# A staged transformer kernel on one core: modulation columns loaded in another order, and VectorE's work reordered at the seams between stages

## The edit

Pairs 2 and 3 of the modulation (the scale) are loaded and multiplied ahead of pairs 0 and 1 (the shift). VectorE copies `x` out of PSUM and squares it, and the root, reciprocal and scaling of the first norm are placed ahead of the shift columns. The constants are loaded in two parts, and eleven or so small loads move from the start into the weight stream. The modulated norms signal every 128x256 tile instead of every second one. Pair 12 moves to the end of the first down-projection, and pair 16 to the end of the mixer's output projection. For `attn` and `mlstm`, VectorE makes `w_lo` of two slabs ahead of `root`, and the scaling of `hT` by the final norm of the first block is spread over later slabs. `wg2g` is made in the attention stage, the two gate products of mLSTM alternate, and three of the four transposes of the output are placed inside the last down-projection, where VectorE makes the squares that ScalarE made.

```diff
     plan = Plan()
     w_in = A["w_in"][0]
-    for p in range(2):
+    for p in (2, 3):
         plan.ada(p, False)
-    for p in range(2):
+    for p in (2, 3):
         plan.group("mod", p)
-        plan.ada(p + 2, False)
-    for p in (2, 3):
+    for p in (0, 1):
+        plan.ada(p, False)
         plan.group("mod", p)
...
+        if 4 in mods:
+            plan.group("mod", mods[4])
...
+    plan.ada(16)
+    plan.group("mod", 16)
...
-ADA = {"f1": ({1: 4, 3: 5, 5: 6, 7: 7, 9: 8}, {0: 9, 1: 10, 2: 11}, {1: 9, 2: 10, 3: 11}),
-       "f2": ({1: 16, 3: 17}, {}, {})}
+ADA = {"f1": ({1: 4, 3: 5, 5: 6, 7: 7, 9: 8}, {0: 9, 1: 10, 2: 11, 3: 12}, {1: 9, 2: 10, 3: 11, 4: 12}),
+       "f2": ({1: 17}, {}, {})}
 PAIRED = ("f1", "f1d", "f2", "f2d", "m0", "m1")
 APART = (4, 5, 6, 7, 8, 9, 10, 11, 12, 16, 17)
+
+
+def turn(p):
+
+    return (p + 2) % 4 if p < 4 else p
...
             for i in range(len(plan.loads)):
                 load(i)
-                if i == 1:
-                    sp.dma_start(cst, A["consts"]).then_inc(s("consts_in"), 16)
-                if i == SLOTS - 1:
+                if i == 0:
+                    sp.dma_start(cst[:, 0:512], A["consts"][:, 0:512]).then_inc(s("consts_in"), 16)
+                if i == 10:
+                    sp.dma_start(cst[:, 512:], A["consts"][:, 512:]).then_inc(s("consts_rest"), 16)
+                if i == 12:
                     wba_in = A["w_in"][0].rearrange("(k p) n -> p k n", p=P)[:, :, 5632:5664]
                     sp.dma_start(wba, wba_in).then_inc(s("wba_in"), 16)
+                if 13 <= i < 17:
+                    j, n = i - 13, ("a_log_fwd", "a_log_bwd", "dt_bias_fwd", "dt_bias_bwd")[i - 13]
+                    sp.dma_start(abc[:, j, :], A[n].broadcast_to([P, HD])).then_inc(s("abc_in"), 16)
+                if 17 <= i < 21:
+                    j, n = i - 17, ("q1", "q2", "k1", "k2")[i - 17]
+                    sp.dma_start(lamv[:, j, :], A[f"attn_lambda_{n}_2"].broadcast_to([P, 64])).then_inc(s("small_in"), 16)
+                if 21 <= i < 23:
+                    sp.dma_start(bif[:, i - 21:i - 20], A[("mlstm_b_i_2", "mlstm_b_f_2")[i - 21]].rearrange("a h -> h a"))\
+                        .then_inc(s("small_in"), 16)
+                if i == 23:
+                    sp.dma_start(wg2, A["mlstm_w_in_2"][0].rearrange("(k p) n -> p k n", p=P)[:, :, 3072:3080])\
+                        .then_inc(s("small_in"), 16)
                 if i == cst2_after:
                     sp.dma_start(cst2, A["consts2"][:, 384:]).then_inc(s("consts2_in"), 16)
...
                 for m in range(2):
                     for kt in ks:
-                        if m == 0 and ready and kt % 2 == 0:
-                            pe.wait_ge(ready[0], ready[1] + (k0 + kt) // 2 + 1)
+                        if m == 0 and ready and kt % ready[2] == 0:
...
@@ -647,7 +670,7 @@
                 half(n, 1, b, hl, False, q == nq - 1, ready)
 
             def u_ready(norm):
-                return s("u_ready"), 4 * SPLIT.index(norm)
+                return s("u_ready"), 8 * SPLIT.index(norm), 1
 
...
                         squares(then, j - 1)
+                if pair:
+                    ada_sums(pair)
                 if then and then not in LATE:
                     squares(then, 3)
+                if pair:
+                    mod_sums(pair)
+
+            def turned_out(c):
+
+                pe.wait_ge(s("hg_ready"), c + 1)
+                for k in (2 * c, 2 * c + 1):
+                    for t in range(2):
+                        mm = pe.transpose(bank(3 + 2 * (k // 4) + t)[:, (k % 4) * P:(k % 4 + 1) * P],
+                                          hg[:, k, t * P:(t + 1) * P], cs("ident"))
+                if c % 2:
+                    mm.then_inc(s("y_T"), 1)
 
             def mlp(name, norm, then):
                 columns(name, 16, U, u_ready(norm), due=norm)
                 for g in range(4):
                     for q in range(4):
-                        slab((name + "d", g, q), (name + "d", g), MIDS, q, 4, (s("mid_ready"), MID[name]))
+                        slab((name + "d", g, q), (name + "d", g), MIDS, q, 4, (s("mid_ready"), MID[name], 2))
                     if g:
                         squares(then, g - 1)
+                    if g and then == "final2":
+                        turned_out(g - 1)
...
-            ada_sums(0)
+            ada_sums(2)
             pe.wait_ge(s("consts_in"), 16)
             pe.wait_ge(s("x_in"), 16)
             for k in range(KD):
                 for t in range(2):
                     mm = pe.transpose(bank(3 + k // 2)[:, (k % 2) * S + t * P:(k % 2) * S + (t + 1) * P],
                                       x_tm[:, t, k * P:(k + 1) * P], cs("ident"))
-            mm.then_inc(s("x_T"), 1)
-            ada_sums(1)
+                if k % 2:
+                    mm.then_inc(s("x_T"), 1)
+            ada_sums(3)
+            for c in range(4):
+                squares("ffn1", c)
             pe.wait_ge(s("params_in"), 16 * NPAR)
             for j, rows in enumerate((ROWS1, ROWS2, ROWS3)):
                 mm = pe.transpose(bank(7)[:, j * P:j * P + rows], prow[0:rows, j, :], cs("ident")[0:rows, 0:rows])
             mm.then_inc(s("prm_T"), 1)
-            mod_sums(0)
-            ada_sums(2)
-            for c in range(4):
-                squares("ffn1", c)
-            mod_sums(1)
-            ada_sums(3)
+            mod_sums(2)
+            mod_sums(3)
             pe.wait_ge(s("bias_in"), 32)
             pe.matmul(bank(6)[0:8, 0:384], relt[0:BUCKETS, :], onehot[0:BUCKETS, :], start=True, stop=True)\
                 .then_inc(s("brow_ps"), 1)
-            mod_sums(2)
-            mod_sums(3)
+            for p in range(2):
+                ada_sums(p)
+                mod_sums(p)
...
+
+            def shifted(name):
+                first = 8 * SPLIT.index(name)
                 shift = {"ffn1": 0, "mix": 3, "ffn2": 6}[name]
-                for c in range(4):
-                    act.wait_ge(s("uf_ready"), first + c + 1)
-                    for k in (2 * c, 2 * c + 1):
-                        op = act.activation(u_hi[:, k, :], uf[:, k, :], ACT.Identity, bias=mod_at(shift)[:, k:k + 1])
-                    op.then_inc(s("u_hi_ready"), 1)
+                for k in range(KD):
+                    if name == "ffn1" and k % 4 == 0:
+                        b, before = plan.bank("mod", k // 4)
+                        act.wait_ge(bank_free[b], before + 1)
+                    act.wait_ge(s("uf_ready"), first + k + 1)
+                    act.activation(u_hi[:, k, :], uf[:, k, :], ACT.Identity, bias=mod_at(shift)[:, k:k + 1])\
+                        .then_inc(s("u_hi_ready"), 1)
 
...
             act.wait_ge(s("cc_set"), 1)
             table(ACT.Sqrt)
-            row_out(0)
-            act.wait_ge(s("x_T"), 1)
-            for b in range(4):
-                act.copy(hT[:, 2 * b:2 * b + 2, :], two(3 + b)).then_inc(s("h_ready"), 1)
-            row_out(1)
             row_out(2)
+            row_out(3)
+            act.wait_ge(s("ss_ready"), 1)
+            act.activation(rms, bank(2)[:, 0:S], ACT.Sqrt, scale=1.0 / D, bias=cc[:, 0:1]).then_inc(s("rms_ready"), 1)
             act.wait_ge(s("brow_ps"), 1)
             link(act.copy(brow, bank(6)[0:8, 0:384]))
             act.dma_start(bias_dram, brow[:, None, :].broadcast_to([8, P, 384])).then_inc(s("brow_out"), 16)
-            row_out(3)
-            act.wait_ge(s("abc_in"), 64)
-            act.wait_ge(s("small_in"), 16 * 7)
+            row_out(0)
+            row_out(1)
             ahead(-1)
...
                 act.activation(lam[:, 2:4], lam[:, 0:2], ACT.Exp).then_inc(s("a_elam"), 1)
                 ahead(plan.slab[("aqkv", 0)])
+                ahead(plan.slab[("aqkv", 1)])
                 norm("attn")
                 act.wait_ge(s("second_ss"), 1)
                 act.activation(mt[:, 1, :], mt[:, 0, :], ACT.Sqrt, scale=1.0 / D, bias=cc[:, 0:1]).then_inc(s("rms2_ready"), 1)
-                for j in range(1, 12):
+                for j in range(2, 12):
                     ahead(plan.slab[("aqkv", j)])
...
                 for j in range(4):
                     ahead(plan.slab[("mqk", j)])
-                    if j == 0:
...
-            def scaled(dst, c, g):
-                for k in (2 * c, 2 * c + 1):
-                    op = dve.scalar_tensor_tensor(dst[:, k, :], hT[:, k, :], g[:, k:k + 1], rstd, mul, mul)
-                return op
-
             def root(name):
                 dve.wait_ge(s("rms_ready"), [n for n in NORMS if not n.startswith("mlp")].index(name) + 1)
                 link(dve.reciprocal(rstd, rms))
 
             def low(name, c):
 
-                dve.wait_ge(s("u_hi_ready"), 4 * SPLIT.index(name) + c + 1)
+                dve.wait_ge(s("u_hi_ready"), 8 * SPLIT.index(name) + 2 * c + 2)
                 g = gain_at(name)
                 for k in (2 * c, 2 * c + 1):
```

(147 more changed lines are left out.)

23 lines of the change are left out of this document (8 added, 15 removed).

## What the kernel has to compute

```python
def first_block(x, c, ...):
    h = x
    c_act = jax.nn.silu(c)
    mod = c_act @ w_ada + b_ada                # 9 vectors of 1,024
    sh1, sc1, g1, sh2, sc2, g2, sh3, sc3, g3 = split(mod, 9)
    u = _modulate(_rmsnorm(h, norm_ffn1), sh1, sc1)      # norm * (1 + sc) + sh
    h = h + 0.5 * g1 * _swiglu(u, w_ffn1_up, w_ffn1_down)
    u = _modulate(_rmsnorm(h, norm_mix), sh2, sc2)
    h = h + g2 * _hybrid_mixer(u, ...)         # gated convolution and delta rule
    u = _modulate(_rmsnorm(h, norm_ffn2), sh3, sc3)
    h = h + 0.5 * g3 * _swiglu(u, w_ffn2_up, w_ffn2_down)
    return _rmsnorm(h, norm_final)

def second_block(x, ...):
    h = x
    for layer in range(2):     # 0: differential attention, 1: chunked mLSTM
        h = h + mixer(rmsnorm(h, g[layer]), ...)
        h = h + sqrelu_mlp(rmsnorm(h, mlp_norm[layer]), mlp_w1[layer], mlp_w2[layer])
    return rmsnorm(h, final_norm)
```

## The kernel as it stood

| | before |
|---|---|
| median of 3 runs | 1607.93 us (1600.17 to 1608.09) |
| profiled execution: time, span | 1604.25 us, 1602.4 us |
| TensorE matmul busy | 1463.2 us (91%) |
| TensorE weight load busy | 1301.8 us (81%) |
| VectorE busy | 971.0 us (61%) |
| ScalarE busy | 713.6 us (45%) |
| GpSimd busy | 538.2 us (34%) |
| mean granted TensorE clock | 0.953 |
| HBM read | 253.75 MB, 160 GB/s over the span |

### Its profile

One profiled execution on the slowest core, in us unless ns is written; L12 is line 12 of the kernel. 1 busy time (PEld: TensorE's weight loads), 2 busy tenths in 40 slices (PEclk: granted clock), 3 DMA queues, 4 the chain that ended last, 5 costly groups with the idle time before them and its releaser, 6 DMA issues.

```text
span 1602.4 us, 27889 instructions
## 1 busy us (share of the span) xinstructions
PE 1463.2 (91%) x12009; PEld 1301.8 (81%) x12009; DVE 971.0 (61%) x1287; ACT 713.6 (45%) x1096; POOL 538.2 (34%) x209
## 2 busy tenths in 40 slices
PE   5899999879889899899999988599999898899998
PEld 2688877869787788878888887498899886788998
DVE  0656544777975446576665554769944663779632
ACT  1554533644334334444555524555544344445442
POOL 0344342212121122334444333045554331245542
PEclk8899999989999999999999989699999998899998
DMA  9786775423233443347655544045655452245650
GB/s 326 188 280 234 251 275 178 158 80 108 80 106 120 147 133 106 132 138 239 218 187 192 169 156 134 0 148 177 198 188 185 132 158 80 79 158 186 207 178 35
DMA packets 236345, 258.16 MB, mean 161 GB/s; under 512 B 8441, under 2 KB 215743, under 8 KB 236223
## 3 DMA queue, kind: packets, MB, share of 16 engines
q1 hardware_dynamic: 229968, 252.17, 47.9%
q10 hardware_dynamic: 6255, 4.22, 1.3%
HBM read 253.75 MB, written 2.62 MB: 160 GB/s over the span
## 4 chain that ended last, share of the span: by engine, by line
PE 63%; DVE 14%; ACT 3%; issue 2%; DVEq 0%; ACTq 0%
PE ps L635 32%; PE ps L629 14%; PE ps L631 7%; DVE sil L1750 2%; DVE mt L1750 2%; DVE w_lo L1560 2%; PE ps L868 2%; PE ps L665 1%; PE ps L842 1%; PE ps L602 1%; PE ps L930 1%; PE ps L831 1%; PE ps L908 1%; ACT w_hi L1083 1%; PE ps L924 1%
## 5 line engine op out<-in xcount | busy, mean ns | idle before, releaser
L584 POOL TENSOR_TENSOR w_lo<-raw,w_hi 128x1024 fp32r<-128x1024 f32 (+1 forms) x204 | 537.7, 2637 | 1043.7 <-ACT w_hi L1083 1043.6
L1083 ACT CAST w_hi<-raw 128x1024 fp32r<-128x1024 f32 (+1 forms) x408 | 414.6, 1047 | 266.5 <-PE ps L635 188.2
L629 PE MATMUL ps<-u_hl,w_hi 128*128 128x512 f32 x1216 | 429.4, 397 | 8.1 <-DVE u_hl L1612 6.0
L635 PE MATMUL ps<-u_hl,w_hi 128*128 128x256 f32 x1856 | 357.0, 294 | 33.7 <-DVE w_lo L1560 16.9
L1560 DVE TENSOR_TENSOR w_lo<-raw,w_hi 128x1024 fp32r<-128x1024 f32 x204 | 287.9, 1413 | 129.1 <-ACT w_hi L1083 127.5
L631 PE MATMUL ps<-u_hl,w_lo 128*128 128x256 f32 x1216 | 341.0, 280 | 0.0
L635 PEld LDWEIGHTS ps<-u_hl,w_hi 128*128 128x128 f32 x1856 | 301.2, 199 | 45.0 <-issue 27.6
L629 PEld LDWEIGHTS ps<-u_hl,w_hi 128*128 128x128 f32 x1216 | 229.0, 188 | 69.7 <-issue 16.6
L635 PE MATMUL ps<-u_hl,w_lo 128*128 128x256 f32 x928 | 268.5, 289 | 0.0
L631 PEld LDWEIGHTS ps<-u_hl,w_lo 128*128 128x128 f32 x1216 | 230.6, 190 | 0.1
L635 PEld LDWEIGHTS ps<-u_hl,w_lo 128*128 128x128 f32 x928 | 184.7, 199 | 0.0
(11 more groups left out here) (365 smaller groups left out, 1681.8 us busy)
## 6 DMA issues: line engine op xcount, KB each, us to landing
raw<-in_mlp_w SPq DMA_DIRECT2D x64, 1024.0 KB, 5.2
raw<-in_w_ffn_up SPq DMA_DIRECT2D x44, 1024.0 KB, 6.3
raw<-in_w_ada SPq DMA_DIRECT2D x36, 1024.0 KB, 7.6
raw<-in_w_in SPq DMA_DIRECT2D x30, 1024.0 KB, 5.2
raw<-in_w_ffn_down SPq DMA_DIRECT2D x16, 1024.0 KB, 5.5
raw<-in_attn_w_in SPq DMA_DIRECT2D x12, 1024.0 KB, 4.9
raw<-in_mlstm_w_in SPq DMA_DIRECT2D x12, 1024.0 KB, 5.1
raw<-in_w_ffn_down SPq DMA_DIRECT2D x8, 768.0 KB, 4.2
```

Source lines behind the costliest of these rows:

```text
L584: pool.tensor_tensor(w_lo[half][:, 0:k, :], src, w_hi[half][:, 0:k, :].bitcast(F32), ALU.subtract).then_inc(low_ready(n, h)[0], 1)
L629: pe.matmul(two(b - 10 + m), x, z, start=(first and kt == ks.start), stop=False, skip_group_check=True)
L635: mm = pe.matmul(bank(b)[:, m * S:(m + 1) * S], a, z[c] if type(z) is tuple else z[:, c, :], start=(first and m == 0 and kt == ks.start an ...
L1083: act.copy(w_hi[t % HALVES][:, 0:k, :], src).then_inc(hi_ready, 1)
```

## Timing with the edit

The kernel needs nearly the same time, 0.37% less.

| | before | after |
|---|---|---|
| median of 20 runs | 1606.97 us (1600.17 to 1612.4) | 1600.0 us (1595.58 to 1608.43) |
| span of the profiled execution | 1602.4 us | 1597.7 us |
| mean granted TensorE clock | 0.953 | 0.954 |

The ratio of after to before is 0.9963, 95% interval 0.9952 to 0.9974: faster by 0.37%, some 6 us (the two medians differ by 7 us), where some 21 us were forecast.

A forecast was written before the change was run, and what follows sets the result against it. TensorE, busy 91% of the span, was taken to bound the kernel by its products. Savings of 8 + 11 + 3 + 3 = 25 us, less about 4, gave 1586 us against 1607.93, range 1575 to 1597.

The forecast's parts named there:

- the first term: Start, before the first up-projection: taking `wg2g`, the reciprocal and scaling out of the line, and small loads off the weight stream, saves 8 us.
- 11 us off the 17.1 us: TensorE's five waits for VectorE's first low half: two slabs ahead of the root and a spread scaling remove about 11 us.
- Single tiles and modulation pairs at the two modulated norms: Mixer and second feed-forward norms: saves part of 2.4 us of the waits for `u` and some root before them, 3 us.
- The end: Kernel's tail: three quarters of 3.65 us of transposes leave it, and squares no longer wait behind ScalarE's copy, 3 us.
- The allowance: Whole kernel: about 4 us taken off, since VectorE's displaced work meets later slabs and small loads stand among the weights.
- the other side: Small strided loads hold SyncE's queue, starving the first up-projection; moved work returns as waits: 1612 us; chance of over 0.5% slower 0.02.

## Review

### Why the prediction was wrong

The prediction was 1586 us, some 21 us below the kernel before. The time was 1600.0 against 1606.97 us, ratio 0.9963.

**Main cause: a transfer that had been hidden came onto the critical path at the start.** The step that failed is the first term, 8 us less at the start. It took VectorE's reciprocal, scaling and `wg2g` for what held back the first product of the up-projection, and put nothing down for the arrival of the first weight slab. VectorE's work moved as forecast: the last modulation column was ready at 35.7 us instead of 43.5. But the change also issued the broadcast of the attention bias (`bias_rows`, 1.57 MB from 8 partitions to HBM) at 26.0 instead of 40.7 us. This transfer is active from about 28 to 60 us, at 49 GB/s, and between 35 and 45 us all transfers together moved only 85 GB/s. The first weight slab, issued 0.5 us behind it, was cast 24 us after its issue, and the first product came 3.6 us later than before instead of 8 us earlier. With this one transfer issued behind the first cast, the slab was cast 6.1 us after its issue, the first product came at 38.4 us instead of 55.8, and the ratio to the kernel before fell from 0.9963 to 0.9895. With it issued earlier in the kernel before (at 34.2 us), the first product came at 71.1 us instead of 52.2 and the kernel took 0.68% more.

The forecast could have seen it in the profile before. Behind the issue at 40.7 us its windows (us, busy time and instructions of each engine, granted clock, DMA share, GB/s) show 125 GB/s and then 51 GB/s:

```profile
50.00:55.00 5.00, 2.82 (x8) 2.18 (x9) 4.81 (x13) 3.18 (x8) 0.00 (x0) 0.58 0.66 125
55.00:60.00 5.00, 5.00 (x24) 4.31 (x23) 2.31 (x4) 3.74 (x5) 1.16 (x1) 0.74 0.45 51
```

The first slab had been cast long before (at 42.1 us), and what held back the first product was a wait of 3.6 us for VectorE. The wait for VectorE hid most of the transfer, and taking away the wait laid the transfer bare.

**The transfer's price does not vanish by placement in the first feed-forward.** Issued behind the first cast, it led to a wait of 9.1 us that ended at 72 us; issued at 162 us, to one of 10.4 us that ended at 192 us. The ratios were 0.9895 and 0.9902, the same within the noise. Without the transfer the stream of slabs and modulation pairs there moves 220 to 300 GB/s (80 to 262 us of the changed kernel), and a lead of four slabs does not bridge some 30 us of much less. No run placed the transfer in the mixer, where the changed kernel moves only some 70 to 120 GB/s between 280 and 520 us and which still lies ahead of the attention that reads it.

**Second cause: the wait at attention's late norm was moved, not removed.** The forecast took 11 us off the 17.1 us in which TensorE waited for VectorE's `w_lo`; these waits fell by 3.6 us, to 13.5. At attention's norm the gain was there: the wait of 7.7 us went, and the kernel gained 7.8 us by the fifth slab. There VectorE scaled two tiles of `hT`, computed `lam` and added the mask to the bias tile `tz`, 6.6 us of work between an eviction and the next `w_lo`, and this `w_lo` itself took 3.24 us. TensorE waited 4.9 us for it. In the 5 us behind the wait it ran at a granted clock of 0.50 (1.2 GHz) with 25 products, where the next 5 us at 1.00 have 43. By the seventh slab 7.5 us of the gain were gone. With only this `w_lo` placed ahead of `lam` and `tz`, the stretch from attention's norm to mLSTM's took 337.7 us instead of 345.7, and the ratio of the kernel was 0.9928. Elsewhere these waits fell less than forecast, or grew: from 5.5 to 3.5 us at mLSTM's norm, and from 2.2 to 4.8 us in the first part of the mixer. Around mLSTM's norm the change gained 4.7 us.

**The smaller terms.** Single tiles and modulation pairs at the two modulated norms were put at 3 us: between the last residual of the first feed-forward and the squares ahead of attention the changed kernel gained 2.2 us. The waits for `u` there went from 4.8 to 0.6 us, while the waits for `w_lo` behind them grew by 2.6; that the one became the other was not tried apart. The end was put at 3 us: from the last residual to the end it is 2.9 us shorter. But of the lead of 4.2 us that the change had at the end of mLSTM's projections 2.4 were lost before the last residual. Two of the moved groups of transposes run in the last down-projection for 0.63 us each, and each residual behind them comes 0.4 us later against before; that was not counted. Most of the rest was lost in the last up-projection, where one slab's eviction follows the other by 5.66 us instead of 5.55; why is open.

**The allowance and the other side.** The 4 us taken off for displaced work were of the right kind and too small: the block in attention alone gave back 7.5 us. The strongest case against named starving loads, which is what happened, but put it down to the small strided loads on SyncE's queue. They were not the cause: in the changed kernel the first of them is issued at 61.9 us, behind the first product, and with all of them in place and only the transfer moved, TensorE was busy 20.0 of 20 us between 60 and 80 us.

**The two repairs together, and the luck in them.** With both the transfer and that `w_lo` moved the kernel took 1588.4 us, ratio 0.9867, near the forecast. The two causes account for most of the difference, but the agreement is in part luck, since the terms do not come out one by one. Of the lead over the kernel before, 13.0 us at the first product, only 2.3 us were left at the mixer's norm, where the forecast had 8; 8.0 us came between attention's norm and mLSTM's and 7.5 us behind it, 15.5 in all, where the forecast had 14 for the waits for `w_lo` and the end, less the allowance of 4. The further 1.4 us that the changed kernel lost between attention's seventh slab and mLSTM's norm are no more than two executions differ there: with only the transfer moved, which changes nothing in this stretch, it took 343.7 us from attention's norm to mLSTM's instead of 345.7.

### What to carry to other kernels

Before a compute chain is taken off the critical path, look for what ran in its shadow: for each transfer of the stretch, when it is issued, how long it keeps the DMA busy, and which load would then be the next to end the wait. A lead won at a seam holds only if VectorE's work behind it is ordered by what TensorE needs next; put each `w_lo` ahead of bookkeeping that nobody waits for. A broadcast from few partitions should be counted as a long occupation of the queues (here 32 us for 1.57 MB), not by its bytes at the rate of the loads.

### What the runs showed of the hardware

- A transfer of 1.57 MB from 8 partitions to HBM ran at about 50 GB/s, with loads beside it (49 GB/s, 28 to 60 us in the changed kernel) and without (51 GB/s at 55 to 60 us in the kernel before, where nothing else was moved). It held back loads of 1 MB spread over 128 partitions: between 35 and 45 us the share of busy DMA time was 0.52 and the sum of all transfers 85 GB/s, where the loads alone moved 408 GB/s at a share of 1.05 at 20 to 25 us. The Trainium skill, "DMA: Bandwidth & Descriptors", section "Rules for kernel authors", says that an outermost dimension below 16 confines a transfer to at most that many DMA engines. The outermost dimension here is 8, and the trace agrees: a share of 0.52 is half of 1.05. No run here spread the broadcast over more partitions, so it was not tried whether this is the whole reason, and why the transfer alone reached no more than 51 GB/s is open.
- VectorE's instructions were stretched to the end of GpSimd's. A `lam` instruction on one column took 2.26 us beside GpSimd's `w_lo` (both ended at 942.8 us) and 0.15 us in the run where nothing stood beside it; VectorE's own `w_lo` took 1.22 us alone and 3.2 to 3.3 us when GpSimd's had begun first. The Trainium skill, "SBUF — State Buffer", section "SBUF: two separate sides", calls the pair of ports that the two engines share an exclusive lock held for a whole instruction. The trace agrees, with 2.26 against 0.15 us. These two instructions made the block in attention 4.1 us longer than their lengths alone (2.11 and 2.02 us).
